# Two-layer streaming encoder trunk: order of the products and of the weight sums at the start of a Strassen pass

**Profile.** How to read it: one execution, slowest core, us unless ns; L and a number is a source line. 1 busy time by engine, 2 the same in 40 slices (tenths; PEclk the granted TensorE clock), 3 DMA queues, 4 the chain that set the end, 5 groups by cost and what they waited for, 6 DMA issues and landing times.

```text
span 1893.1 us, 31889 instructions
## 1 busy us (share of the span) xinstructions
PE 1834.6 (97%) x13095; PEld 1726.3 (91%) x13095; DVE 1356.6 (72%) x1798; ACT 868.6 (46%) x1368; POOL 53.2 (3%) x68
## 2 busy tenths in 40 slices
PE   8799999999998999999989999999999989999997
PEld 8799999999998999999979999998998879889986
DVE  7866876657777866886778678766656778668855
ACT  6443554334445543554455435544423455435542
POOL 0000000000000000000000000000123000000000
PEclk9899999999999999999999999999999999999999
DMA  7123223331222233223222323233212123333231
GB/s 187 69 87 114 90 92 103 118 122 66 68 68 73 95 95 106 90 101 101 78 78 101 98 93 101 93 114 115 79 67 68 67 68 101 97 104 101 94 113 61
DMA packets 81495, 176.81 MB, mean 93 GB/s; under 512 B 7172, under 2 KB 12580, under 8 KB 81352
## 3 DMA queue, kind: packets, MB, share of 16 engines
q1 hardware_dynamic: 80936, 174.49, 28.8%
q10 hardware_dynamic: 416, 0.29, 0.0%
HBM read 171.35 MB, written 3.41 MB: 92 GB/s over the span
## 4 chain that ended last, share of the span: by engine, by line
PE 85%; DVE 9%; ACT 3%; issue 2%; DMA 0%; SPq 0%; DVEq 0%; ACTq 0%
PE psum L1771 18%; PE psum L1830 12%; PE psum L1832 12%; PE psum L1833 12%; PE psum L1872 8%; PE psum L1781 6%; PE psum L1779 3%; PE psum L1780 3%; PE psum L1784 3%; PE psum L1783 3%; DVE rms L1196 1%; DVE wl L1062 1%; ACT fh L596 1%; DVE fl L1178 1%; ACT wh L534 1%
## 5 line engine op out<-in xcount | busy, mean ns | idle before, releaser
L1830 PE MATMUL psum<-fh,wh 128*128 128x264 f32 (+1 forms) x2016 | 590.3, 293 | 35.8 <-DVE fl L1162 19.9
L1832 PE MATMUL psum<-fl,wh 128*128 128x264 f32 (+1 forms) x2016 | 573.3, 284 | 0.0
L1833 PE MATMUL psum<-fh,wl 128*128 128x264 f32 (+1 forms) x2016 | 573.0, 284 | 0.0
L1830 PEld LDWEIGHTS psum<-fh,wh 128*128 128x128 f32 x2016 | 382.7, 190 | 41.9 <-DVE fl L1162 21.0
L1832 PEld LDWEIGHTS psum<-fl,wh 128*128 128x128 f32 x2016 | 382.2, 190 | 2.7
L1833 PEld LDWEIGHTS psum<-fh,wl 128*128 128x128 f32 x2016 | 382.1, 190 | 0.0
L1062 DVE TENSOR_TENSOR wl<-raw,wh 128x1024 fp32r<-128x1024 f32 x189 | 233.2, 1240 | 152.4 <-ACT wh L534 152.3
L534 ACT ACTIVATE wh<-raw 128x1024 fp32r<-128x1024 f32 x190 | 199.5, 1055 | 273.7 <-PE psum L1771 160.2
L1771 PE MATMUL psum<-xs,wh 128*128 128x264 f32 (+1 forms) x1120 | 204.5, 301 | 4.6 <-DVE xs L1149 3.4
L1781 PE MATMUL psum<-hs,wh 128*128 128x512 f32 x528 | 208.3, 395 | 0.0
L1771 PE MATMUL psum<-hs,wh 128*128 128x512 f32 (+2 forms) x760 | 192.5, 349 | 0.8 <-DVE hs L1281 0.8
(11 more groups left out here) (303 smaller groups left out, 2861.0 us busy)
## 6 DMA issues: line engine op xcount, KB each, us to landing
raw<-in_w_gate_up SPq DMA_DIRECT2D x175, 512.0 KB, 3.6
raw<-in_w_down SPq DMA_DIRECT2D x64, 384.0 KB, 3.2
raw<-in_w_down SPq DMA_DIRECT2D x64, 320.0 KB, 2.9
raw<-in_od_in SPq DMA_DIRECT2D x21, 512.0 KB, 3.5
raw<-in_ev_in SPq DMA_DIRECT2D x18, 512.0 KB, 3.5
raw<-in_ev_out SPq DMA_DIRECT2D x8, 512.0 KB, 3.5
raw<-in_od_out SPq DMA_DIRECT2D x8, 512.0 KB, 3.4
x<-in_x_t SPq DMA_DIRECT2D x8, 264.0 KB, 5.0
```

The source lines that it names most:

```text
L1830: pe.matmul(psum[:, bank, 0:w], wh[:, slot, cols], high_x, start=start and j == 0, stop=False, skip_group_check=True)
L1832: pe.matmul(psum[:, bank, 0:w], wh[:, slot, cols], low_x, start=False, stop=False, skip_group_check=True)
L1833: last = pe.matmul(psum[:, bank, 0:w], wl[:, slot, cols], high_x, start=False, stop=j == 3, skip_group_check=True)
```

**Starting point.**

| what | before |
|---|---|
| time, median of 3 runs | 1895.7 us (1893.13 to 1896.35) |
| profiled execution: time / span | 1894.9 us / 1893.1 us |
| TensorE matmul (PE) busy | 1834.6 us, 97% |
| TensorE weight load (PEld) busy | 1726.3 us, 91% |
| DVE busy | 1356.6 us, 72% |
| ACT busy | 868.6 us, 46% |
| mean granted TensorE clock | 0.989 of full |
| chain that ended last | PE 85%, DVE 9%, ACT 3%, issue 2% |

**Task.**

```
for layer in range(2):
    h = h + 0.5 * swiglu(rmsnorm(h, g[0]), w_gate[layer, 0], w_up[layer, 0], w_down[layer, 0])
    u = rmsnorm(h, g[1])
    h = h + (even_mixer(u) if layer == 0 else odd_mixer(u))   # conv || window attention; pooling || mLSTM
    h = h + 0.5 * swiglu(rmsnorm(h, g[2]), w_gate[layer, 1], w_up[layer, 1], w_down[layer, 1])
return rmsnorm(h, final_norm)[:, 16:]

def swiglu(h, w_gate, w_up, w_down):          # 1024 -> 2816 -> 1024
    return (silu(h @ w_gate) * (h @ w_up)) @ w_down
def rmsnorm(x, g):
    return x * rsqrt(mean(x * x, -1) + 1e-6) * g
```

**Modification.** In the first group of each pass, the order of TensorE becomes p1, p5 of the first tile, p1, p5 of the second, then both p2, then (block's first pass) the sum of squares, p7 and p6 of each, p4, p3, p3, p4. Before it was p1, p1, p7, p6, sums, p2, p5, p7, p3, p6, p4, p2, p5 with the second tile's p3 and p4 inside the next group; now they end inside the first. p5 starts its own bank, and DVE adds the part u to it afterwards (`c22`). T1's high part gets its own step with B11's; the sum of squares is two fp32 matmuls into two banks. The weight sums and splits for the first group move between the steps of each x tile, and the standard tiles of block 0 take the two-halves form (264 tokens each) instead of 272 + 256. Its core:

```diff
-B11, B12, B21, B22, T1, T3, T2, T4 = range(8)
+B11, B12, T1, B21, B22, T3, T2, T4 = range(8)
+HIGH_AT = {B11: 0, T1: 1, B22: 2, T3: 3, T2: 4, T4: 5}
...
-            def first_form(v, m, real):
-                act.activation(fh[:, 0, m, 0:width(real)], halves(x[:, m, :], real)[:, 0, :], ACT.Copy,
-                               scale=gain(v, m)).then_inc(fh_ready, 1)
+            def first_forms(q, j, real):
+                w = width(real)
+                act.wait_ge(t1_ready, 4 * q + j + 1)
+                act.activation(fh[:, 0:2, j, 0:w], ff[:, B11:T1 + 1:2, j, 0:w], ACT.Copy).then_inc(first_high, 1)
+                act.activation(ff[:, T2, j, 0:w], ff[:, T1, j, 0:w], ACT.Copy, scale=-1.0).then_inc(t1_negative, 1)
             def other_forms(q, j, real):
+                w = width(real)
                 act.wait_ge(t_ready, 4 * q + j + 1)
-                act.activation(fh[:, 1:6, j, 0:width(real)], ff[:, B22:T4 + 1, j, 0:width(real)], ACT.Copy).then_inc(fh_ready, 1)
+                act.activation(fh[:, 2:6, j, 0:w], ff[:, B22:T4 + 1, j, 0:w], ACT.Copy).then_inc(others_high, 1)
...
+            def pair_root(v, real):
+                act.wait_ge(stat_done, v + 1)
+                act.activation(halves(rms, real), psum[:, 3:8:4, 0:width(real)], ACT.Sqrt, scale=1.0 / D_MODEL,
                                bias=eps_sb[:, 0:1]).then_inc(root_ready, 1)
...
             def out_tiles(name, q):
-                n, t, g, v, real = CHUNK[name], TILE[name], GROUP[q, 0][0], V_FFN[q], real_from(name)
+                n, t, g, real = CHUNK[name], TILE[name], GROUP[q, 0][0], real_from(name)
                 for i in range(KT):
+                    if i == 7:
+                        warm(ACT.Sqrt)
                     if i < 4:
                         next_high(n + i)
+                    act.wait_ge(acc_free, t + i + 1)
+                    x_gain(q, i, real)
+                    if i == 2:
+                        high_a11(g)
+                    if i == 7:
+                        p1_copy(2 * g, real)
+                    x_high(q, i, real)
                     if i == 4:
+                        high_s1(g)
+                    if i == 5:
+                        high_s2(g)
+                    if i == 6:
                         high_s3(g)
-                        high_s2(g)
-                    if i == 5:
-                        high_s1(g)
-                    if i == 6:
+                    if i == 7:
                         high_s4(g)
-                    act.wait_ge(acc_free, t + i + 1)
-                    x_tile(q, i, real)
-                    if i == 3:
-                        high_a11(g)
-                high_a22(g)
-                high_sum(v)
...
             def c22(n, real):
                 to = halves((up2 if n % 2 else gate2), real)[:, 1, :]
+                g = n // 2
                 dve.wait_ge(p7_out, n + 1)
-                dve.wait_ge(p5_done, n + 1)
+                if leads(g):
+                    u = halves((up2 if n % 2 else gate2), real)[:, 0, :]
+                    bank = psum[:, 4 * (n % 2) + 1, 0:width(real)]
+                    added = 2 * (leading(g) - 1) + n % 2 + 1
+                    dve.wait_ge(u_out, n + 1)
+                    dve.wait_ge(p5_done, n + 1)
+                    dve.tensor_tensor(bank, bank, u, ALU.subtract).then_inc(u_added, 1)
+                    dve.wait_ge(u_added, added)
+                else:
+                    dve.wait_ge(p5_done, n + 1)
                 dve.tensor_tensor(to, to, psum[:, 4 * (n % 2) + 1, 0:width(real)], ALU.subtract).then_inc(c22_out, 1)
...
+                    if g == first:
+                        if (q, p) == (0, 0):
+                            low_s4(g)
+                        low_a22(g)
+                        low_a11(g + 1)
+                        sum_s3(g + 1)
+                        if q and not p:
+                            norm(V_FFN[q], real)
+                        c22(2 * g, real)
+                        c22(2 * g + 1, real)
+                        c21(2 * g, real)
+                        low_s3(g + 1)
+                        gate_a_out(g, real)
+                        sum_s1(g + 1)
+                        sum_s2(g + 1)
+                        c21(2 * g + 1, real)
+                        gate_b_scale(g, real)
+                        continue
+                    if g > first + 1:
                         c22(2 * g - 1, real)
...
             def out_tiles(name, q):
                 n, t, g, v, real = CHUNK[name], TILE[name], GROUP[q, 0][0], V_FFN[q], real_from(name)
                 for i, m in enumerate(ORDER):
-                    if i == 4:
-                        sum_s1(g)
-                        sum_s2(g)
-                        low_s3(g)
-                    if i == 6:
-                        sum_s4(g)
                     dve.wait_ge(chunk_done, n + i + 1)
                     residual(m, acc_slot(t + i), real).then_inc(acc_free, 1)
                     if i < 4:
                         next_low(n + i)
-                    x_tile(q, i, real)
-                    if i == 3:
+                    if i == 4:
+                        sum_s1(g)
+                    if i == 5:
+                        sum_s2(g)
+                    if i == 6:
+                        low_s1(g)
+                    if i == 7:
+                        sum_s4(g)
+                    x_sums(q, i, real)
+                    if i == 2:
                         low_a11(g)
+                    if i == 4:
                         sum_s3(g)
-                    if i == 4:
+                    if i == 6:
                         low_s2(g)
-                    if i == 5:
-                        low_s1(g)
-                    if i == 6:
-                        low_s4(g)
-                low_a22(g)
-                low_sum(v)
...
-            def std_gate(slot, count):
-                rest = spare[:, 1, 0:BACK]
-                dve.tensor_tensor(gate[:, FRONT:L], back(slot, 0), rms[:, FRONT:L], ALU.mult)
-                dve.tensor_tensor(rest, back(slot, 1), rms[:, FRONT:L], ALU.mult).then_inc(back_scaled, 1)
-                dve.tensor_tensor(gate[:, 0:FRONT], front(slot), rms[:, 0:FRONT], ALU.mult)
-                dve.wait_ge(back_scaled, count)
-                dve.tensor_tensor(gate[:, FRONT:L], gate[:, FRONT:L], rest, ALU.add).then_inc(acc_free, 1)
-            def std_up(f, slot):
-                rest = spare[:, 2, 0:BACK]
-                dve.tensor_copy(rest, back(slot, 1)).then_inc(up_back, 1)
-                dve.wait_ge(up_back, 2 * f + 1)
-                dve.tensor_tensor(rest, back(slot, 0), rest, ALU.add).then_inc(up_back, 1)
+                    if i == 7:
+                        low_s3(g)
+                    x_low(q, i, real)
+                low_s4(g)
+            def std_gate(f):
+                dve.wait_ge(chunk_done, 2 * f + 1)
+                scaled(two(gate[:, :]), 2 * f % 4).then_inc(acc_free, 1)
+            def std_up(f):
+                dve.wait_ge(chunk_done, 2 * f + 2)
                 dve.wait_ge(silu_ready, f + 1)
-                dve.tensor_tensor(up[:, 0:FRONT], front(slot), gate[:, 0:FRONT], ALU.mult).then_inc(acc_free, 1)
-                dve.wait_ge(up_back, 2 * f + 2)
-                dve.tensor_tensor(up[:, FRONT:L], rest, gate[:, FRONT:L], ALU.mult).then_inc(prod_ready, 1)
+                dve.tensor_tensor(two(up[:, :]), acc((2 * f + 1) % 4), two(gate[:, :]), ALU.mult).then_inc(acc_free, 1)
...
+            def pair_sums(v, real):
+                t = TILE[down_name(PASS_OF_V[v], 0)]
+                pe.wait_ge(acc_free, tiles_before(t, 1))
+                pe.wait_ge(acc_free, tiles_before(t, 3))
+                pe.wait_ge(ss_ready, KT * (v + 1))
+                lo, w = (N_META, BACK) if real else (0, HALF)
+                for h in range(2):
+                    last = pe.matmul(psum[:, 4 * h + 3, 0:w], ones[:, :], ss[:, lo + w * h:lo + w * (h + 1)], start=True, stop=True)
+                last.then_inc(stat_done, 1)
...
             def p5(n, real, q=None):
                 s, g = n % 2, n // 2
                 pe.wait_ge(s1_low, g + 1)
-                pe.wait_ge(u_copied, n + 1)
-                product(wh, form_slot("s1", g), s, T1, 4 * s + 1, False, real, q).then_inc(p5_done, 1)
...
                         p1(n, real, new)
-                        if q == 3 and p == 0:
-                            fresh(n + 1, 2)
-                            pe.matmul(psum[:, 5, 0:BACK], wh[:, 4, 0:P], fh[:, 0, 0, 0:BACK], start=True, stop=True)
+                        p5(n, real, new)
                         p1(n + 1, real, new)
+                        p5(n + 1, real, new)
+                        p2(n, real, new)
+                        p2(n + 1, real, new)
+                        if q and not p:
+                            pair_sums(V_FFN[q], real)
                         p7(n, real, new)
                         p6(n, real, new)
-                        if q and not p:
```

(216 more changed lines are left out.)

255 lines of the change are left out of this document (139 added, 116 removed).

**Outcome.** Faster: a run takes 1.6% less time than it did.

The changed kernel takes 1863.66 us (median of 4 runs, 1863.19 to 1864.39) against 1895.27 us for the kernel before (4 runs); the ratio is 0.9835 with a 95% interval of 0.9818 to 0.9852, so 31.6 us faster. The forecast was 1869 us.

What follows compares the result with a forecast made beforehand. TensorE was taken to bound the kernel nearly everywhere, starving at block starts. 35 us of waits plus 5 for the clock, less 5 of waiting that stays and 8 of new costs, gave 27 us gained: 1869 us, range 1857 to 1885.

Steps and rivals of the forecast that it cites:

- 9 us of early work against a longest wait of 8.1 us: At block starts, four products (5.8 us) and two p2 (3.5 us) run before the last x tile's T forms, covering most waits.
- 35 us of waits, 5 of which stay: At the four block starts, eight TensorE waits for low parts of x's forms total 35.0 us; all but 5 us go.
- plainer standard tiles shorten DVE's queue: In block 0, DVE was busy 12.77 of 14 us while TensorE waited; plainer standard tiles shorten that queue.
- 5 us for the clock: Over the four block starts, TensorE returns from waits at a lower granted clock; an estimated 5 us lost to this is regained.
- 8 us for the closed first groups: Eight passes lose 1 us each: early weight forms, an extra DVE add per tile, norm work before p3, less second-group slack.
- The strongest way to the other side: Closed first group stalls TensorE on DVE about 5 us in each of eight passes, 40 us; old waits shrink only 30: 1906 us.
- The standard tiles cost TensorE nothing: Block 0's plainer standard tiles cost TensorE nothing: a step of five matmuls and one of six both last 0.73 us.

**Why the prediction came out right.**

The prediction said 1869 us in a range of 1857 to 1885; measured was 1863.66 us. Total and direction hold. Its terms hold less well, and two misses partly cancel.

- **The main cause.** The starts of blocks 1 to 3 give 26.0 us of the profiled execution's 30.5 us: TensorE waited 23.6 us there for the forms of x and now waits for none of them, and the clock behind these waits no longer falls. Two parts of the change make it. TensorE does the products that need only the early forms first, and DVE and ScalarE do the weight sums between the steps of an x tile, so that the last forms are complete 5.9 us after the input projection and not 11.7 us. With the order alone undone the kernel took 1884.12 us, with the placing alone undone 1884.43 us, with both 1901.19 us: the changed kernel needs both. The prediction priced the order only (9 us of early work against a longest wait of 8.1 us) and did not see the 6 us by which the forms come earlier. Without those the first forms hold the first p1: with the placing undone they did, for 3.8, 0.8 and 4.8 us. That the early work covers late forms shows in the same run, where the last ones of block 1 came 9.9 us after the input projection and cost no wait; in the kernel before they came at 11.7 us and cost 4.3 us. How much of the order's 20.5 us is due to the forms is not shown. With the order undone TensorE waited 11.4 us more in the three blocks, and none of that for forms: 9.1 us were for the sum of squares and its root, which stood behind p7 and p6 in the kernel before and ahead of them in that run.
- **35 us of waits, 5 of which stay.** Half right. In blocks 1 to 3, 23.6 us of waits for forms went to none. The step that failed is block 0: the prediction counted its 11.4 us among those to be covered, because plainer standard tiles shorten DVE's queue. That queue was full in the kernel before (from 13 to 72 us DVE was busy 52.8 of 59 us), and it did get shorter (43.1 us in the same stretch). But behind it stood the next limit: DVE now waited 3.8 and 1.3 us for weight loads, which were queued behind a 1.3 MB store of the attention's bias table, and TensorE still waited 8.1 us once. With one copy of the table stored ahead of the loads and the 128 copies made behind them, the kernel took 1858.72 us, 4.9 us less, and the wait was 3.0 us. Everything up to block 1's out-projection, block 0 included, gained 1.7 us.
- **5 us for the clock.** Right in kind, a little small. The waits fell by 23.4 us and the span by 30.5; the 7 us between are a remainder and were not measured by themselves, but TensorE's busy time fell by 6.9 us and the mean clock rose from 0.989 to 0.996. That waits lower the clock was tested: with 30 and 38 idle matmuls put in two of the waits, the kernel with the placing undone went from 1884.43 to 1880.28 us and the clock of that stretch from 0.88 to 1.00. It also fits that undoing the order and undoing the placing each cost 20 us, where the waits that they added were 11.4 and 13.0 us.
- **8 us for the closed first groups.** Near in size, not in kind. TensorE now waits 3.0 us for the root at three block starts and 4.9 us, in eight passes, for the copy between banks (0.7 us before): 7.2 us more. The prediction laid it to DVE, the norm and the added sum; no wait of TensorE in the trace ends on those. Nor is it spread evenly: from the last p2 of block 1's first pass to a steady p2 of its second it is 90.61 us before and 90.81 us after, 0.2 us and not 1 us. The strongest way to the other side, 5 us of stall on DVE in each of the eight passes, did not come; at the start of block 1 TensorE waits 1.5 us in all.
- **The standard tiles cost TensorE nothing.** As forecast for one step: a step of six matmuls in the changed kernel lasts from 50.52 to 51.25 us, 0.73 us as before. But TensorE came to its first product 1.45 us later (59.36 us against 57.91), among it a wait of 1.15 us for the sum of squares that the kernel before did not have. No run took this part alone, so what it costs in sum is not shown.
- **Not in the prediction: the mixers' inputs.** In the down passes ahead of them, one of the two weight splits now stands behind the residual. With this put back the kernel took 1867.28 us, 3.6 us more: by the starts of matmuls that both kernels have, 2.0 us at the odd mixer, whose wait went back from 0.6 to 2.5 us, and 1.1 us at the even one.

The sum, in the order of the prediction: of 35.0 us of waits 26.9 went (30 forecast), 7.2 us of new ones came (8), 7.1 are left for the clock (5), and all other waits, the mixers' inputs above all, fell by 3.7 (0). That is 30.5 us against 27.

**What to carry to other kernels.**

Where an engine starts a stage by waiting for operands that others make, look at both ends: what work needs only the operands that are ready first, and what other work stands in the makers' queues ahead of the last ones. Undoing either cost about 20 us here, and the second is seen only in the makers' timeline, where a residual was taken 6 us after its tile was done. Price a wait of TensorE of some microseconds with the clock behind it (here 20.5 us for 11.4 us of waits and 20.8 us for 13.0), and ask of an in-order queue whether it is full or stands still for a transfer before expecting less work in it to help: here it was full, and once it was shorter the transfer held it.

**What the runs showed of the hardware.**

- The clock behind a wait is not a function of the wait alone. Before the odd mixer a wait of 2.54 us was followed by a granted clock of 0.94 over 29 us in the kernel before and by 1.00 in the run with the splits put back. At the start of block 1, 7.35 us of waiting in the kernel before gave 0.94 over 28 us, and 4.7 us in the run with the order undone gave 0.88 over 29 us. The clock has two levels, 2.4 and 1.2 GHz; a mean of 0.88 over 29 us is, by estimate, some 7 us at the lower one. The Trainium skill, page "TensorE: Matmul & The Clock Gate", section on the clock gate, says that the number of slow matmuls at the start of one and the same kernel varies from run to run. The traces agree: the code up to block 1 is the same in the changed kernel and in the run with the order undone, and the first four matmuls of the first standard tile lasted 1.22 us in one and 0.72 us in the other. The pair of equal waits shows the like in the middle of two kernels.
- A store from 8 partitions to HBM in rows of 1280 bytes ran slowly and at length: in the changed kernel 47 GB/s from 25 to 35 us with the DMA engines busy 0.45 of the time, where the loads of the first 13 us ran at 317 GB/s. A 512 KB weight load issued at the end of that stretch landed after 14.1 us, and after 4.6 us with the table's copies moved behind the loads. The stretch holds hardly anything but this store:

```profile
25.00:35.00 10.00, 8.86 (x72) 8.67 (x72) 8.53 (x9) 9.87 (x17) 0.64 (x2) 1.00 0.45 47
```
